# Late normalization of two layers with GpSimd multiplying by the factors, and the local attention woven into the heads of the latent attention

### Which function is being tuned?

```python
def rms_norm_2(x, g):
    return x * rsqrt(mean(x * x, -1) + 1e-6) * g

x = rms_norm(x) * final_gain              # the end of the first block
for l in range(2):
    h = rms_norm_2(x, norm_g[l])
    q_lat, kv_lat, k_rope, g_mla, c_h, c_b, c_c, g_conv, s_q, s_k, s_v, g_swa = split(h @ w_in)
    # latent attention: 8 heads, causal over 512 tokens
    q = rms_norm_2(rms_norm_2(q_lat, q_a_norm) @ w_qb, q_norm)
    k, v = rms_norm_2([rms_norm_2(kv_lat, kv_a_norm) @ w_kvb, k_rope], k_norm), ...
    y_mla = softmax(rope(q) @ rope(k).T * 96 ** -0.5, causal) @ v * silu(g_mla)
    # short convolution
    y_conv = c_b * causal_conv3(c_c * c_h, conv_w) * silu(g_conv)
    # local attention: 4 blocks of 128 queries, each over 256 keys; 8 heads, 2 of keys and values
    s = rms_norm_2(s_q, q_norm) @ rms_norm_2(s_k, k_norm).T / 8 - slope * dist
    y_swa = softmax([s, sink], window 128)[..., :-1] @ s_v * silu(g_swa)
    x = x + concat(y_mla, y_conv, y_swa) @ w_out
```

### Which lines change?

Late norm: the input of each layer's products is now X times the gain alone (for layer 0 the product of both gains), split while the product that makes X is still giving its later rows. The sums of squares are taken between row 3 and row 4 of the first dense product, and the factors spread behind row 7. The factor of each token is then put on the products: GpSimd multiplies the copied tiles (gates, one input of the convolution twice, its result), VectorE does it while it evicts the local attention's gates, ScalarE while it evicts that attention's values, and the latents and the local queries and keys, which are normalized anyway, take it in through the epsilon of their own norm. In layer 0 VectorE applies the first block's final norm to X itself (`residual`) behind the latents.

The order: one string for every engine, in which `q` is a step of the queries and keys, `h` of the heads, `x` of the local attention, `d` of the dense work and `y` the splitting of the heads' results. The local attention has 20 steps of its own (scores of one half `a`, of the other and the softmax `b`, the factor `r`, transposes `t`, values `s`), which now begin behind the ninth pair of head and dense steps. In the heads the reciprocal and GpSimd's multiplication come one step later in the order. Some buffers move.

```diff
@@ -25,6 +25,10 @@
 PREP = "zpzzpz" + "smzpm" + "szpmzp" + "sssss" + "zps" + "zpss" + "zpss" + "zps" + "zps"
 MIX = ("rrrrarrrrarrrrra" + "ssssrrrrrrrra" + "sssrrrrrrrra" + "srrrrsrrrra" + "srrsrrsrrsrra" + "srrrrrrrra"
        + "rrrrasrrrrs" + "rgsrgsrsrsrrsrsr" + "ogooog")
+LAYER = ("qqqd" * 4 + "q" + "hd" * 9 + "hdx" * 3 + "hd" + "hdx" * 5 + "hd" + "hdxx" * 2 + "hdx" + "hdxx" + "hdxy" + "dx"
+         + "xdxdx" + "ddd")
+WINDOW = "a0 b0 r0 t0 s0 a1 b1 r1 t1 s1 a2 b2 r2 a3 b3 t2 r3 s2 t3 s3".split()
+HOME, BEFORE = [0, 0, 1, 0], [None, 0, None, 1]
 
...
@@ -227,6 +231,8 @@
         self.omm, self.omk = self.nst[:, 544:558], self.nst[:, 560:564]
         self.GC = self.nst[:, 572:604].rearrange("p (n c) -> p n c", n=4)
         self.r_, self.r2_, self.re_ = self.nst[:, 0:4], self.nst[:, 4:8], self.nst[:, 608:612]
+        self.gg, self.e2, self.q2 = self.nst[:, 544:552], self.nst[:, 552:556], self.nst[:, 560:564]
+        self.RR, self.RF = self.nst[:, 8:520], R(129.75, 512)
         self.diag = self.nst[:, 8:520].rearrange("p (q t) -> p q t", q=4)
...
-        self.Y = [self.pair(*a) for a in ((83, 85), (87, 89), (91, 93), (95, 97), (99, 101), (109.5, 111.5), (113.5, 115.5),
-                                          (117.5, 103), (43, 45), (47, 49), (51, 53), (55, 57))]
+        self.Y = [self.pair(*a) for a in ((83, 85), (87, 89), (91, 93), (75, 77), (79, 81), (109.5, 111.5), (113.5, 115.5),
+                                          (117.5, 103.5), (43, 45), (47, 49), (51, 53), (55, 57))]
...
-        self.ZZ, self.WP, self.SO = [R(43, 8, 256), R(51, 8, 256)], [R(75, 2, 2, 512), R(59, 2, 2, 512)], R(67, 4, 512)
+        self.ZZ, self.WP, self.SO = [R(43, 8, 256), R(51, 8, 256)], [R(95.5, 2, 2, 512), R(67, 2, 2, 512)], R(59, 4, 512)
...
-        self.norm_two()
         for l in range(2):
-            if l == 1:
-                self.norm("l1")
...
         self.latents(l)
-        rest = self.dense_rest(l)
-        self.weave((self.qk(l), 3), (self.some(rest, 4), 1))
-        self.weave((self.heads(l), 1), (self.some(rest, 19), 1))
-        self.weave((self.windows(l), 2), (rest, 1))
+        self.play(LAYER, q=self.qk(l), h=self.heads(l), x=self.windows(l), d=self.dense_rest(l))
         act, dve, pool = k.s("y_act"), k.s("y_dve"), k.s("y_pool")
         each = [[(act, (l, "hi", r)), (pool if r % 2 else dve, (l, "lo", r))] for r in range(12)]
         o = f"o{l}"
@@ -1013,10 +1001,18 @@
     def latents(self, l):
         k = self.k
         pe, act, dve = k.s("lat_pe"), k.s("lat_act"), k.s("lat_dve")
-        ready = self.split_h("l1", False) if l else [
-            [(k.s("norm_act"), ("g", "hi", r)), (k.s("norm_pool") if r % 2 else k.s("norm_dve"), ("g", "lo", r))]
-            for r in range(8)]
-        self.dense_rows([(self.name, n) for n in range(4)], ready, [128, 128, 128, 32])
+        na, nd = k.s("norm_act"), k.s("norm_dve")
+        names = ("l1",) if l else ("f", "g")
+        ready = [[(na, (names[-1], "hi", r)), (nd, (names[-1], "lo", r))] for r in range(8)]
+        tiles, M = [(self.name, n) for n in range(4)], [128, 128, 128, 32]
+        self.dense_rows(tiles, ready, M, range(4))
+        for name in names:
+            self.token_sums(name)
+            self.give((name, "sums"), (nd, (name, "mean")))
+        self.dense_rows(tiles, ready, M, range(4, 8))
+        for name in names:
+            self.spread(name)
+            self.give((name, "spread"), (na, (name, "R")))
...
             for g in range(2):
                 for kb in kbs:
...
-                C(s - 2)
-                yield
+        for step, n in WINDOW:
+            n = int(n)
+            if step == "a":
+                A(n, 0)
+            elif step == "b":
+                A(n, 1)
+            elif step == "t":
+                B(n)
+            elif step == "s":
...
                 self.wait_ge(D, (f"o{l}", n))
+                self.wait_ge(k.s("norm_dve"), ("f", "x", n))
                 self.tt(k.Xk[n], k.bank[f"o{l}", n][:, :], k.Xk[n], ALU.add).then_inc(*x3.inc((l, n)))
                 if l == 0 and n:
+                    self.lower("l1", n - 1, k.pc("ng1", n - 1))
                     self.add_square("l1", n - 1)
             if l == 0:
+                self.lower("l1", 7, k.pc("ng1", 7))
                 self.add_square("l1", 7)
 
     def add_square(self, name, r):
...
-                self.stt(lo, x, shift[r], hi.bitcast(F32), ALU.add, ALU.subtract).then_inc(*dve.inc((name, "lo", r)))
-            elif r % 2 == 0:
-                self.wait_ge(act, (name, "hi", r))
-                self.low(lo, x, hi).then_inc(*dve.inc((name, "lo", r)))
-            yield
-
-    def norm_two_rows(self):
-
-        k = self.k
-        pe, act, dve, pool = k.s("norm_pe"), k.s("norm_act"), k.s("norm_dve"), k.s("norm_pool")
...
-            yield
+        first = "l1" if l else "f"
+        self.wait_ge(pe, (first, "sums"))
+        self.ts(r_, k.bank[first, "sums"][:, 0:4], 1.0 / 1024, ALU.mult, 1e-6, ALU.add).then_inc(*dve.inc((first, "mean")))
+        self.wait_ge(act, (first, "sqrt"))
+        self.e.reciprocal(r_, r_).then_inc(*dve.inc((first, "root")))
+        rt = r_
+        if not l:
+            self.wait_ge(dve, ("f", "root"))
+            self.tt(e_, r_, r_, ALU.mult).then_inc(*dve.inc(("f", "square")))
+            self.wait_ge(dve, ("f", "square"))
+            self.wait_ge(pe, ("g", "sums"))
+            self.tt(r2, k.bank["g", "sums"][:, 0:4], e_, ALU.mult).then_inc(*dve.inc(("g", "scaled")))
+            self.wait_ge(dve, ("g", "scaled"))
+            self.ts(r2, r2, 1.0 / 1024, ALU.mult, 1e-6, ALU.add).then_inc(*dve.inc(("g", "mean")))
+            self.diag("f", "h2", r_)
+            self.wait_ge(act, ("g", "sqrt"))
+            self.e.reciprocal(r2, r2).then_inc(*dve.inc(("g", "root")))
+            self.wait_ge(dve, ("g", "root"))
+            self.tt(r2, r2, r_, ALU.mult).then_inc(*dve.inc(("g", "both")))
+            rt = r2
+        self.wait_ge(dve, SOFAR)
+        self.tt(k.q2, rt, rt, ALU.mult).then_inc(*dve.inc((l, "factor")))
+        self.wait_ge(dve, (l, "factor"))
+        self.e.reciprocal(k.q2, k.q2).then_inc(*dve.inc((l, "inverse")))
+        self.wait_ge(dve, (l, "inverse"))
+        self.ts(k.e2, k.q2, 1e-6, ALU.mult).then_inc(*dve.inc((l, "e2")))
+        self.diag("l1" if l else "g", "g" if l else "f", rt)
+
+    def residual(self, r):
+
+        k = self.k
+        X = k.Xk[r]
+        self.wait_ge(k.s("norm_act"), ("f", "R"))
+        self.wait_ge(k.s("norm_sq"), ("g", r))
+        self.wait_ge(k.s("norm_dve"), ("g", "lo", r))
+        self.stt(X, X, k.pc("fgain", r), k.RF, ALU.mult, ALU.mult).then_inc(*k.s("norm_dve").inc(("f", "x", r)))
 
     def shift_scale(self, g):
         k = self.k
...
                 self.add_square("g", n - 1)
         self.add_square("f", 7)
         self.add_square("g", 7)
+        self.lower("g", 7, k.gg[:, 7:8])
 
     def layer(self, l):
         k = self.k
         self.latents(l)
-        rest = self.dense_rest(l)
-        self.weave((self.qk(l), 3), (self.some(rest, 4), 1))
-        self.weave((self.heads(l), 1), (self.some(rest, 19), 1))
+        self.play(LAYER, q=self.qk(l), h=self.heads(l), x=self.windows(l), d=self.dense_rest(l), y=self.head_splits(l))
+        self.gated(l, range(8, 12))
+
...
         for m in range(4):
             self.out_split(l, m)
-        self.weave((self.windows(l), 2), (rest, 1))
-        self.gated(l, range(8, 12))
+        yield
 
     def out_split(self, l, m):
         k = self.k
...
             else:
-                self.wait_ge(k.s("rest_dve"), (l, "yc", m - 4))
+                self.wait_ge(k.s("rest_pool"), (l, "ys", m - 4))
             src = k.SO[:, m - 8, :] if m >= 8 else k.YC[:, m - 4, :]
...
         k = self.k
         pe, act, dve = k.s("lat_pe"), k.s("lat_act"), k.s("lat_dve")
         ST = k.LST
-        self.dense_tiles(4, self.norm_apply("l1", [k.pc("ng1", r) for r in range(8)]) if l else self.norm_two_rows())
+        self.ahead()
+        for r in range(8):
+            self.blocks(4)
+            if r == 4:
+                self.token_factors(l)
+        rt = k.r_ if l else k.r2_
         ps = k.bank[l, "lsum"]
         self.wait_ge(pe, (l, "lsum"))
-        self.ts(ST[:, 0:4], ps[:, 0:4], 1.0 / 256, ALU.mult, 1e-6, ALU.add).then_inc(*dve.inc((l, "qmean")))
-        self.ts(ST[:, 4:8], ps[:, 4:8], 1.0 / 128, ALU.mult, 1e-6, ALU.add).then_inc(*dve.inc((l, "mean")))
+        self.wait_ge(k.s("norm_dve"), (l, "e2"))
+        self.stt(ST[:, 0:4], ps[:, 0:4], 1.0 / 256, k.e2, ALU.mult, ALU.add).then_inc(*dve.inc((l, "qmean")))
+        self.stt(ST[:, 4:8], ps[:, 4:8], 1.0 / 128, k.e2, ALU.mult, ALU.add).then_inc(*dve.inc((l, "mean")))
+        self.wait_ge(pe, (l, "ropet"))
+        self.wait_ge(k.s("norm_dve"), (l, "factor"))
+        self.tt(k.KRt, k.bank[l, "ropet"][:, 0:128].rearrange("p (q d) -> p q d", q=4),
```

(215 more changed lines are left out.)

155 lines of the change are left out of this document (57 added, 98 removed).

### What does the profiler show before the change?

How to read it: one execution, slowest core, us unless ns; L and a number is a source line. 1 busy time by engine, 2 the same in 40 slices (tenths; PEclk the granted TensorE clock), 3 DMA queues, 4 the chain that set the end, 5 groups by cost and what they waited for, 6 DMA issues and landing times.

```text
span 1618.4 us, 23623 instructions
## 1 busy us (share of the span) xinstructions
PE 1483.0 (92%) x10032; PEld 1153.0 (71%) x10032; DVE 802.2 (50%) x1255; ACT 584.1 (36%) x1012; POOL 270.1 (17%) x225
## 2 busy tenths in 40 slices
PE   5999697987899999999989899998898899998899
PEld 3777576875678888888866687767686678776677
DVE  7766856244543323323364655457544555546652
ACT  4365231245342222222223434233623344333441
POOL 0000223101001101100012324322201332232210
PEclk9999898989999999999989999999998999999999
DMA  9239143521222223233221121111122112211122
GB/s 356 84 108 123 57 147 131 161 92 40 78 74 96 91 94 102 91 124 95 100 80 53 39 79 65 66 53 53 52 91 98 40 52 79 65 66 52 52 70 86
DMA packets 51368, 143.11 MB, mean 88 GB/s; under 512 B 13248, under 2 KB 17984, under 8 KB 50496
## 3 DMA queue, kind: packets, MB, share of 16 engines
q1 hardware_dynamic: 51264, 141.60, 27.5%
HBM read 136.90 MB, written 4.69 MB: 87 GB/s over the span
## 4 chain that ended last, share of the span: by engine, by line
PE 75%; DVE 11%; ACT 7%; issue 4%; POOL 2%; DMA 1%; SPq 1%; POOLq 0%; DVEq 0%; ACTq 0%
PE b L401 73%; ACT arena L2155 4%; DVE arena L1267 2%; PE b L404 2%; DVE arena L1275 2%; DVE arena L2118 1%; POOL arena L2802 1%; ACT tile L2158 1%; ACT ring L2158 1%; DVE X L1267 1%; DVE tile L1267 1%; DVE ringr L1267 1%; DVE arena L1943 1%; DMA arena<-scr_yd 1%; DMA cst<-in_cst 1%
## 5 line engine op out<-in xcount | busy, mean ns | idle before, releaser
L401 PE MATMUL b<-tile,ring 128*128 128x512 f32 (+1 forms) x1840 | 662.2, 399 | 13.4 <-ACT tile L2158 7.7
L401 PE MATMUL b<-HR,ring 128*128 128x512 f32 (+1 forms) x944 | 389.7, 413 | 37.5 <-DVE arena L1267 12.4
L401 PEld LDWEIGHTS b<-tile,ring 128*128 128x128 f32 (+1 forms) x1840 | 347.7, 190 | 101.4 <-issue 20.3
L1267 DVE TENSOR_TENSOR ringr<-ring,ring 128x1024 fp32r<-128x1024 f32 x186 | 254.8, 1374 | 246.7 <-ACT ring L2158 245.7
L401 PE MATMUL b<-HR,ringr 128*128 128x512 f32 (+1 forms) x944 | 375.0, 397 | 0.0
L401 PE MATMUL b<-arena 64*64 64x64 f32 (+10 forms) x3104 | 231.4, 289 | 32.9 <-issue 10.8
L2158 ACT ACTIVATE ring<-ring 128x1024 fp32r<-128x1024 f32 x186 | 195.0, 1054 | 161.4 <-DMA ring<-in_ws 161.4
L401 PEld LDWEIGHTS b<-HR,ring 128*128 128x128 f32 (+1 forms) x944 | 180.5, 191 | 88.7 <-issue 22.4
L401 PEld LDWEIGHTS b<-arena 64*64 64x64 f32 (+5 forms) x3104 | 151.5, 153 | 101.2 <-issue 71.4
L401 PEld LDWEIGHTS b<-HR,ringr 128*128 128x128 f32 (+1 forms) x944 | 179.9, 191 | 46.0 <-issue 0.3
L401 PE MATMUL b<-tile,ringr 128*128 128x512 f32 x448 | 178.6, 399 | 0.0
(11 more groups left out here) (123 smaller groups left out, 1205.3 us busy)
## 6 DMA issues: line engine op xcount, KB each, us to landing
ring<-in_ws SPq DMA_DIRECT2D x218, 512.0 KB, 3.5
arena<-in_ws SPq DMA_DIRECT2D x15, 512.0 KB, 15.3
arena<-in_lw SPq DMA_DIRECT2D x2, 1280.0 KB, 6.2
X<-in_xT SPq DMA_DIRECT2D x2, 1024.0 KB, 6.1
arena<-scr_kpad SPq DMA_DIRECT2D x8, 256.0 KB, 11.8
X<-in_xT SPq DMA_DIRECT2D x1, 2048.0 KB, 8.3
outT<-X SPq DMA_DIRECT2D x8, 256.0 KB, 3.0
arena<-in_cst SPq DMA_DIRECT2D x1, 1088.0 KB, 5.9
```

What stands on the lines that cost most here:

```text
L401: return self.e.matmul(out, lhsT, rhs, start=start, stop=stop, skip_group_check=True)
L1267: return self.e.tensor_tensor(out=out, in0=a, in1=b, op=op)
```

### What were the times without the change?

| | us |
|---|---|
| median of 3 runs | 1622.49 |
| lowest, highest | 1617.04, 1625.16 |
| the profiled execution, its own time | 1620.2 |
| its span in the trace | 1618.4 |
| PE busy | 1483.0 (92%) |
| DVE busy | 802.2 (50%) |
| ACT busy | 584.1 (36%) |
| POOL busy | 270.1 (17%) |

### Did it help?

About level: a run takes 0.37% less time than it did.

The changed kernel takes 1616.32 us (median of 5 runs, 1615.06 to 1617.62); the kernel before, run beside it, 1622.26 us. The ratio is 0.9963, 95% interval 0.9947 to 0.998: 0.4% faster, a sixth of the 34 us that were forecast.

What follows compares the result with a forecast made beforehand. TensorE was taken to bound the kernel, with its idle time and the low clock behind it to be won: 19 (late norm) + 28 (order) - 13 (what comes back) = 34 us, giving 1588 us, range 1566 to 1610.

Steps and rivals of the forecast that it cites:

- Late norm: Ahead of each layer's first product: TensorE's idle gaps and low clock go, 11 us in layer 0, 8 in layer 1.
- the product would start without a wait: Each layer's first product begins without waiting for root, spread, multiplication and split; part of the 19 us.
- New order: Local attention spread over the heads: TensorE's waits and low clock there estimated at 14 us a layer, 28 in all.
- dense tiles would cover each chain: Local attention among the heads: dense tiles cover its chains, so most of the estimated 14 us a layer should go.
- What comes back: Costs of the change in the layers, 13 us taken off: 6 for X and 7 for the rest.
- the eight multiplications of X on VectorE: Layer 0, ahead of queries and keys: eight at 0.74 us cost 6 us.
- the rest: GpSimd's some twenty multiplications a layer, up to 1.37 us each, and more evictions sharing the head phase's banks: 7 us.
- two of them stand ahead of each use of a convolution input: Two of GpSimd's multiplications lie between eviction and use of each convolution input; within the 7 us for the rest.
- The strongest way to the other side: Loaded GpSimd falls behind; heads wait some 3 us each, 48 us in both layers, giving 1636 us; slower overall 0.07.
- The direction: Whole kernel: faster by over 0.5% at 0.86, within 0.5% at 0.07, slower at 0.07.

### Why was the prediction right in its direction and wrong in its size?

The change gained 6 us where 34 were forecast, for two causes. The larger against the forecast is the new order, which was to be worth 28 us and gave 7: alone, with the old norm, it took 1614.1 us against 1621.0 before, because the waits behind the first scores of the heads only fell from 14.9 to 8.5 us in layer 0, with more than half of them left in other places, while TensorE's busy time rose by 2.2 us. The second is that even these 7 us and the 10 of the late norm alone (1611.0 us with the old order) do not add up: together they gain 0.4%, because in the new order the twenty multiplications by the factors that the late norm gives GpSimd in each layer fall on top of the heads and the local attention. With those multiplications cut to 16 of their 512 columns, all else unchanged, the kernel took 1599.3 us, 17 us less than the changed kernel and 22 us less than before. From the heads' first scores to the layer's end, in which both layers took 302.5 us before, the changed kernel needs 305.2 us on average, the order alone 298.5 and the late norm alone 303.7: the late norm costs 6.7 us a layer there in the new order and 1.2 in the old.

In the two layers of the profiled executions, where 5.6 us were gained, 28 us are missing against the forecast: 20 in the order (8.0 for 28), 6 in what the late norm costs behind the first scores (13.4 for 7), and 2 in the late norm up to them (11.0 for 19 less the 6 that the multiplications of X were to cost).

How a multiplication on GpSimd reaches TensorE is seen near the end of layer 0's heads. GpSimd, VectorE and ScalarE of the changed kernel (timeline: start, duration, instruction, count, and in brackets the idle time and what ended it):

```profile
1063.94 3.21 POOL L2858 TENSOR_TENSOR arena<-arena,nst 128x512 f32<-128x512 f32 x2 [8.00 <-ACT arena L2201]
1067.11 3.61 POOL L2858 TENSOR_TENSOR arena<-arena 128x2048 f32<-128x2048 f32 x1
...
1064.55 1.25 DVE L1262 TENSOR_TENSOR arena<-arena 128x8 f32<-128x8 f32 x1
...
1068.98 1.76 DVE L1266 TENSOR_SCALAR arena<-arena 128x4 f32<-128x4 f32 x1
...
1070.78 0.69 ACT L2198 ACTIVATE arena<-b,arena 128x512 f32<-128x512 f32 x1 [6.91 <-DVE arena L1266]
```

and of the same kernel with the factors on 16 columns:

```profile
1060.75 1.08 POOL L2858 TENSOR_TENSOR arena<-arena,nst 128x16 f32<-128x16 f32 x2 [10.10 <-ACT arena L2201]
1061.86 3.61 POOL L2858 TENSOR_TENSOR arena<-arena 128x2048 f32<-128x2048 f32 x1
...
1061.36 0.18 DVE L1262 TENSOR_TENSOR arena<-arena 128x8 f32<-128x8 f32 x1
...
1064.73 0.76 DVE L1266 TENSOR_SCALAR arena<-arena 128x4 f32<-128x4 f32 x1
...
1065.53 0.69 ACT L2198 ACTIVATE arena<-b,arena 128x512 f32<-128x512 f32 x1 [4.85 <-DVE arena L1266]
```

The two factors of a convolution input (3.21 us for both) run while VectorE adds 8 columns, and that takes 1.25 instead of 0.18 us. They also push GpSimd's multiplication of the local attention's probabilities back: it starts 1.1 us behind the reciprocal that it needs, and 0.1 us behind it with few factor columns. VectorE's scaling of 4 columns, the last step before the exponentials of the last head, ends only with that multiplication, in both kernels (at 1070.74 us, GpSimd's at 1070.72; at 1065.49 us, GpSimd's at 1065.47), and takes 1.76 instead of 0.76 us. The 2.1 us that ScalarE's exponentials start later against the work before them are the two together (1.07 + 1.00), and TensorE's wait for the copies behind them is 4.05 instead of 2.22 us. Layer 1 shows the same 1.76 us.

The Trainium skill says of the two engines (SBUF — State Buffer, section "Who interferes with whom") that the port pair they share is an exclusive lock, that VectorE contends for it with two inputs in SBUF and can with such a scaling, and that whoever comes second is blocked for the whole of the other's instruction. The trace agrees, by the durations and ends just given.

That the scaling stands beside this multiplication at all comes from the new order: with the order alone it took 0.77 us and ended at 1074.98 us, GpSimd at 1074.96, while with the late norm and the old order each head's took 0.17 us. From the kernel with the order alone:

```profile
1071.35 3.61 POOL L2812 TENSOR_TENSOR arena<-arena 128x2048 f32<-128x2048 f32 x1 [11.58 <-DVE arena L2139]
...
1074.21 0.77 DVE L1271 TENSOR_SCALAR arena<-arena 128x4 f32<-128x4 f32 x1
```

The other part is the clock. The 16 products behind the wait for block 1's copies, in the changed kernel, with the factors on 16 columns, and with the order alone:

```profile
1083.22 6.72 PE L407 MATMUL b<-arena 128*64 128x512 f32 x16 [4.05 <-DVE arena L1273]
...
1077.98 4.10 PE L407 MATMUL b<-arena 128*64 128x512 f32 x16 [2.22 <-DVE arena L1273]
...
1087.47 5.79 PE L405 MATMUL b<-arena 128*64 128x512 f32 x16 [2.20 <-DVE arena L1278]
```

In the changed kernel they took 6.7 us, at a granted clock of 0.60 over 1083 to 1090 us, and with few factor columns 4.1 us at 1.00. But the order alone had a wait as short, and its products still took 5.8 us. The length of the wait does not settle the clock, and up to 1.7 of the 7.7 us a layer that the factors cost may be the clock's and not theirs.

Point by point:

- Late norm, forecast at 19 us: in the changed kernel it gave 11.0 us (6.2 in layer 0, 4.8 in layer 1, up to the first scores). That the product would start without a wait was right: the first product and what stood ahead of it fell from 38.4 to 24.0 us and from 34.5 to 23.1 us, 25.8 us in all and more than was forecast. The step that failed was to stop the account there, with nothing put down for what moves behind the product: 14.8 us came back up to the first scores of the heads, 9.7 of them between the product and the queries and keys. The spreading of the factors and ScalarE's copies of them moved to just behind that product, where TensorE waits 0.8 and 1.2 us in layer 0 and 1.3 us in layer 1. There, in what was forecast as won, the low clock came back. With the spreading moved behind the latents' sums, the kernel took 1608.4 us, 9 us less than the changed kernel by the ratios, and the clock of layer 1's queries and keys went from 0.83 in three stretches to 1.00; that of layer 0 stayed at a mean of 0.90.
- New order, forecast at 28 us of vanished waits and of low clock behind them: alone it took the waits of layer 0 behind the first scores from 14.9 to 8.5 us, and 8 us off the two layers. Of the 6.4 us of waits, 2.2 came back as TensorE's busy time, which rose from 287.6 to 289.8 us. The step that failed was that dense tiles would cover each chain, so that most of the waits would go. They did not cover block 1, whose transposes and values stand side by side, nor block 3, whose reciprocal stands on VectorE behind the splits of the heads' results. With block 1's values a step later in the changed kernel's order and the splits behind block 3's reciprocal, these two waits fell from 4.0 to 0.5 and from 7.0 to 3.6 us, but a third, for ScalarE's copy behind block 3's multiplication, grew to 5.5 us, and 6 us were won.
- What comes back, forecast at 13 us (6 for the eight multiplications of X on VectorE, 7 for the rest): the eight took 5.7 us together but cost TensorE no wait that the traces show. Its waits in the queries and keys grew by 0.7 us (one from 2.1 to 2.8) in layer 0 and by the same in layer 1, where nothing multiplies X, and with GpSimd's factors on 16 columns they were back, with the eight in place. The rest was too small: GpSimd's factors cost 7.7 us a layer behind the first scores, 15.4 in all. That two of them stand ahead of each use of a convolution input was named; cutting these alone took the kernel to 1604.4 us and brought back 4.7 us a layer. Not counted was that some instructions of VectorE stand still while GpSimd multiplies, which the trace of the kernel before already shows (below).
- The strongest way to the other side, that GpSimd falls behind and the heads wait 3 us each, did not happen: in the heads before the local attention TensorE has one wait, of 0.6 us, as before the change. GpSimd's load came in through VectorE and the last head's exponentials instead.
- The direction was right: faster, but by 0.4% where 2.1% was forecast, outside the range.

What stays open: of the 7.7 us a layer that GpSimd's factors cost, 3.0 belong to the twelve that are not the convolution's, and no run parts them. The factors were not cut in the old order, so that they cost little there is read from the 1.2 us of the whole late norm. The combinations (the late norm and the later spreading with the old order, say) were not run. And the clock differs between executions of one kernel: the late norm alone took 1609.5 to 1616.7 us, at mean clocks of 0.967 to 0.958, so a difference of one or two microseconds between two profiled executions shows little.

### What carries over to other kernels?

When work is taken out of the way of one stage, follow each piece to its new place and read what stands beside it there: a wait of a microsecond between narrow products can cost more than itself, by the clock. Two changes that each lean on idle time should be counted together, for a gap that one engine had in the old order may be none in the new one. Waits that a new order is to remove should be followed chain by chain: here more than half of them stood there again in other places. And an elementwise pass handed to GpSimd is not free even where GpSimd idles: look at which short VectorE instructions of the critical chain will run at the same time.

### What did the runs show of the hardware?

While GpSimd multiplies, an instruction of VectorE whose inputs both lie in SBUF can stand almost still. In the kernel before already, one split of weights on VectorE, 1.23 us elsewhere, took 4.22 us beside a multiplication of 128x2048 on GpSimd, and ended 1.08 us behind it (1107.63 and 1106.55 us), as if it had begun only then. The splits beside GpSimd's other large multiplications of that layer took 2.52, 3.26 and 3.27 us. VectorE's additions with an input in PSUM took 0.29 us beside such a multiplication, no more than elsewhere. From the timelines of the kernel before:

```profile
1102.95 3.60 POOL L2799 TENSOR_TENSOR arena<-arena 128x2048 f32<-128x2048 f32 x1 [11.49 <-DVE arena L2127]
...
1103.41 4.22 DVE L1267 TENSOR_TENSOR ringr<-ring,ring 128x1024 fp32r<-128x1024 f32 x1 [0.54 <-ACT ring L2158]
```

And the granted clock of TensorE fell without any long wait: two waits of 0.79 and 1.17 us between products of 128 columns and of 1 column were followed by a stretch at 0.68. The 24 products of one column that took 5.28 us there took 2.73 us at a granted clock of 1.00 where no wait stood ahead of them, near the ratio of the chip's two levels (1.2 and 2.4 GHz). The waits alone do not settle it: behind the same two, 0.78 and 1.17 us, the 24 took 3.84 us in the kernel with the factors on 16 columns. Without a wait ahead:

```profile
1235.61 2.73 PE L407 MATMUL b<-cst,arena 128*128 128x1 f32 x24
```
